# The scan's weighted keys made by ScalarE, one activation per head, instead of VectorE

## What was changed

The multiplication of the turned keys by their weights leaves VectorE's program, where it was one operation of 128x512 per step and direction, and enters ScalarE's as four Copy activations of 128x128, each with a scale per partition. In ScalarE's program they stand, for each direction, ahead of the Exp of that direction's `em`. The semaphore that announces `kw` becomes one that ScalarE raises.

```diff
-KIND_OF |= {name: "scan_ac" for name in "dec e end".split()}
+KIND_OF |= {name: "scan_ac" for name in "kw dec e end".split()}
...
-KIND_OF |= {name: "scan_ve" for name in "kw p h cell h_gated".split()}
+KIND_OF |= {name: "scan_ve" for name in "p h cell h_gated".split()}
...
+        def weigh_keys(s, d):
+            c = chunk_at(s, d)
+            ac.wait_ge(*at("k_turned", s, d))
+            if s:
+                ac.wait_ge(*at("added", s - 1, d))
+            for h in range(NH):
+                ins = ac.activation(kw[d][:, h, :], psum[4 * d + 1][:, blocks(h)], ACT.Copy, scale=t.COL[:, c, 16 + 4 * d + h:17 + 4 * d + h])
+            ins.then_inc(*up("kw", s, d))
+
         for s in range(STEPS):
             outputs = s >= 2
...
             for d in range(2):
                 c = chunk_at(s, d)
+                weigh_keys(s, d)
                 if outputs:
                     ac.wait_ge(*at("masked", s, d))
...
         for s in range(STEPS):
             outputs = s >= 2
             for d in range(2):
-                s_, t_ = psum[4 * d], psum[4 * d + 1]
-                c = chunk_at(s, d)
-                ve.wait_ge(*at("k_turned", s, d))
-                if s:
-                    ve.wait_ge(*at("added", s - 1, d))
-                wa = t.COL[:, c, 16 + 4 * d:20 + 4 * d].unsqueeze(2).to_broadcast([P, NH, P])
-                ve.tensor_tensor(kw[d][:, :, :], as_heads(t_), wa, ALU.mult).then_inc(*up("kw", s, d))
+                s_ = psum[4 * d]
                 if outputs:
                     ve.wait_ge(*at("k_by_q", s, d))
                     ve.wait_ge(*at("e", s, d))
```

## What the kernel has to compute

```python
def mlstm_scan(q, k, v, ig, fl, state):
    def step(carry, inp):
        c0, n0, m0 = carry
        ...
        s = jnp.einsum('bhjd,bhsd->bhjs', qc, kc) * jnp.exp(logw - m[..., None])
        dec = jnp.exp(inter - m)
        num = jnp.einsum('bhjs,bhsd->bhjd', s, vc) + dec[..., None] * jnp.einsum('bhjk,bhkv->bhjv', qc, c0)
        ...
        hc = num / jnp.maximum(jnp.abs(den), jnp.exp(-m))[..., None]
        ...
        wa = jnp.exp(a - m_new[..., None])
        dn = jnp.exp(tot + m0 - m_new)
        c_new = dn[..., None, None] * c0 + jnp.einsum('bhs,bhsk,bhsv->bhkv', wa, kc, vc)
        ...
        return (c_new, n_new, m_new), hc
```

## Where the time went without the edit

| | |
|---|---|
| time, median of 3 runs (lowest, highest) | 2025.15 us (2020.71, 2028.01) |
| the profiled execution's own time | 2030.66 us |
| its span in the trace | 2029.3 us |
| busy share of the span: TensorE, VectorE, ScalarE, GpSimd | 93%, 63%, 42%, 9% |
| in 283 to 356 us (steps 2 to 9 of the scan): busy us of 73 on TensorE, VectorE, ScalarE, GpSimd | 65.50, 64.44, 30.03, 35.02 |
| granted TensorE clock in that stretch | 1.00 |

### One profiled run, no edit

How to read it: one execution, slowest core, us unless ns; L and a number is a source line. 1 busy time by engine, 2 the same in 40 slices (tenths; PEclk the granted TensorE clock), 3 DMA queues, 4 the chain that set the end, 5 groups by cost and what they waited for, 6 DMA issues and landing times.

```text
span 2029.3 us, 21219 instructions
## 1 busy us (share of the span) xinstructions
PE 1890.7 (93%) x8528; PEld 1456.8 (72%) x8528; DVE 1271.0 (63%) x1530; ACT 846.1 (42%) x1102; POOL 182.2 (9%) x109
## 2 busy tenths in 40 slices
PE   5999698999999989948999999999959999999998
PEld 4454368478888878737888888887847888876786
DVE  4399448676222134376989889898961475974235
ACT  5221123313112121626888787878842223234210
POOL 0100024000000000000111111121100000300003
PEclk8999899999999999969999999999969999999999
DMA  9112110450111131447999999999961111110412
GB/s 359 66 46 90 58 42 2 149 175 21 61 33 63 38 125 69 171 180 301 373 402 385 384 399 386 402 383 394 365 213 58 42 42 42 42 42 21 153 55 83
DMA packets 99316, 340.63 MB, mean 168 GB/s; under 512 B 9169, under 2 KB 40885, under 8 KB 74642
## 3 DMA queue, kind: packets, MB, share of 16 engines
q1 hardware_dynamic: 88514, 312.44, 40.4%
q0 software_dynamic: 4608, 16.78, 3.2%
q10 hardware_dynamic: 6096, 10.05, 1.3%
HBM read 313.79 MB, written 25.21 MB: 167 GB/s over the span
## 4 chain that ended last, share of the span: by engine, by line
PE 71%; DVE 18%; DMA 4%; ACT 4%; issue 2%; SPq 0%; ACTq 0%; DVEq 0%
PE bank L961 5%; PE bank L963 5%; PE bank L962 5%; PE bank L1004 4%; DVE conv_acc L1765 4%; PE bank L1005 4%; PE bank L1006 4%; PE bank L735 4%; PE bank L736 4%; PE bank L737 4%; DVE expert_w_lo L2017 4%; DMA wslot<-in_experts 3%; PE bank L747 3%; PE bank L665 2%; PE bank L1145 2%
## 5 line engine op out<-in xcount | busy, mean ns | idle before, releaser
L2017 DVE TENSOR_TENSOR expert_w_lo<-wslot,expert_w_hi 128x2048 fp32r<-128x2048 f32 x192 | 431.2, 2283 | 21.4 <-ACT expert_w_hi L1426 21.2
L1426 ACT CAST expert_w_hi<-wslot 128x2048 fp32r<-128x2048 f32 x192 | 358.2, 1912 | 47.2 <-DMA wslot<-in_experts 46.9
L961 PE MATMUL bank<-expert_w_hi,expert_xT_hi 128*128 128x512 f32 x512 | 201.9, 394 | 5.4 <-DVE expert_xT_lo L2021 5.4
L963 PE MATMUL bank<-expert_w_hi,expert_xT_lo 128*128 128x512 f32 x512 | 200.3, 391 | 0.0
L962 PE MATMUL bank<-expert_w_lo,expert_xT_hi 128*128 128x512 f32 x512 | 200.1, 391 | 0.0
L1004 PE MATMUL bank<-XFT_hi,block_w_hi 128*128 128x512 f32 x416 | 170.9, 411 | 5.1 <-DVE block_w_lo L2060 3.7
L1005 PE MATMUL bank<-XFT_lo,block_w_hi 128*128 128x512 f32 x416 | 166.3, 400 | 0.0
L1006 PE MATMUL bank<-XFT_hi,block_w_lo 128*128 128x512 f32 x416 | 166.1, 399 | 0.0
L643 PE MATMUL bank<-XT,wslot 128*128 128x512 f32 (+1 forms) x320 | 124.7, 551 | 0.9 <-DVE COL L1781 0.9
L735 PE MATMUL bank<-XT_hi,slot_part 128*128 128x512 f32 x320 | 125.2, 391 | 0.0
L737 PE MATMUL bank<-XT_hi,slot_part 128*128 128x512 f32 x320 | 124.5, 389 | 0.0
(11 more groups left out here) (435 smaller groups left out, 3529.4 us busy)
## 6 DMA issues: line engine op xcount, KB each, us to landing
wslot<-in_experts SPq DMA_DIRECT2D x192, 1024.0 KB, 10.5
wslot<-in_w_in SPq DMA_DIRECT2D x16, 1024.0 KB, 5.2
FT<-in_w_ada SPq DMA_DIRECT2D x12, 1024.0 KB, 5.2
wslot<-in_w_in SPq DMA_DIRECT2D x4, 2048.0 KB, 13.3
wslot<-in_w_ada SPq DMA_DIRECT2D x3, 2048.0 KB, 15.4
x_rows<-in_x SPq DMA_DIRECT2D x8, 512.0 KB, 8.2
H<-in_w_ada SPq DMA_DIRECT2D x4, 1024.0 KB, 5.2
wslot<-ld_rows SPq DMA_DIRECT2D x2, 2048.0 KB, 12.6
```

The costliest lines, as they stand in the source:

```text
L961: pe.matmul(bank[:, :], x_hi[:, kk, :], t.e_hi[r][:, k, :], start=kk == 0, stop=False)
L963: mm = pe.matmul(bank[:, :], x_lo[:, kk, :], t.e_hi[r][:, k, :], start=False, stop=kk == KD - 1)
L1426: ac.copy(t.e_hi[r][:, :, :], e_raw[r]).then_inc(*up("e_hi", n))
L2017: ve.tensor_tensor(t.e_lo[r][:, :, :], e_raw[r], t.e_hi[r][:, :, :].bitcast(F32), ALU.subtract).then_inc(*up("e_lo", n))
```

## Expected

The prediction took VectorE and TensorE together to bound a scan step with outputs (9.35 us). Eight steps at 0.8 us give 6.4 us, the first about 1 us more, sum 7.4 us: 2032.5 us, range 2026.5 to 2039 us.

## On the chip

Change in run time: +0.31%.

With the change the kernel takes 2033.24 us (median of 8 runs, 2028.83 to 2037.11); the kernel before, in runs beside it, 2026.68 us (8 runs, 2020.71 to 2029.05). The ratio on record is 1.0031, with a 95% interval of 1.0018 to 1.0044: 0.31% slower, 6.3 us of 2026.68 us, with 3.6 to 8.9 us inside the interval. The profiled execution of the changed kernel took 2034.38 us, with a span of 2033.1 us. Busy time over the whole span moved as the edit says: VectorE from 1271.0 to 1258.2 us, ScalarE from 846.1 to 863.2 us.

What follows compares the result with a forecast made beforehand.

Steps and rivals of the forecast that it cites:

- Taking the multiplications from VectorE buys little: Scan step with outputs: two multiplications of 0.69 us leave VectorE, which would only wait longer for TensorE's numerators.
- The loss is direction 1's Exp behind late keys: ScalarE, scan steps with outputs: direction 1's Exp ends near 315.0 us, delaying VectorE's second denominators; 0.8 us per step.
- A Copy beside an Exp needs no table load: ScalarE: a Copy from PSUM already runs next to an Exp there without a table load.
- The first step costs about 1 us more than the others: First scan step with outputs: all sixteen ScalarE activations stand in a row, costing about 1 us more.
- The context steps hide the change: Scan steps on the context: the change is hidden behind value products.
- The sum, 7.4 us: Whole kernel: eight steps with outputs give 6.4 us, the first about 1 us more; 7.4 us lost.
- The way to the other side: ScalarE: Copies from PSUM pipeline so well that the loss per step falls to 0.2 us; time 2027 us, not slower.

## Afterwards

### Why the prediction was right

The change makes the kernel 0.31% slower, 2033.24 us against 2026.68 us, interval 0.18 to 0.44%. The main cause is shown: in each of the eight scan steps with outputs, VectorE's product for direction 1 waits for an Exp that ScalarE now runs behind direction 1's weighted keys (2.34 us of waiting in a step behind the first), and from the second of these steps on the keys to be weighted are there only 0.7 us after the previous step's last state. The period of a step rises from 9.35 to 9.95 us. With the weighted keys put behind the Exps on the same engine, and nothing else changed, the period is 9.32 us and the kernel takes 0.9989 of its time before [0.9977, 1.0001].

- *Taking the multiplications from VectorE buys little, since it would only wait longer for TensorE.* Right. With the weighted keys behind the Exps, VectorE is rid of two multiplications that held it 0.6 us each, and it waits 1.72 us per step for TensorE instead of 0.61 us; the period moves by 0.03 us. VectorE was busy 88% of this stage (64.44 of 73 us), but the multiplications stood in the 3.5 us from the last state to the second denominators, which TensorE bounds: it must turn direction 1's keys and multiply them by the queries before the numerators. The 5.8 us that VectorE then works without a wait are untouched.
- *The loss is direction 1's Exp behind late keys, about 0.8 us per step.* Right in its mechanism; its size, 0.8 us, was a third above the 0.6 us measured. The forecast took 2 x 1.28 = 2.56 us for the eight activations; they took 2.29 us. A set of four Copies spends 1.14 us and hands over to the Exps after 1.01 us, and the Exps overlap with what follows them. So the denominators of direction 0 start 4.13 us after the last state, not 4.35 us, against 3.5 us before: 0.6 us per step. With direction 1's keys alone on ScalarE the period was 9.99 us, with direction 0's alone 9.36 us.
- *A Copy beside an Exp needs no table load.* Right: in the scan each kernel shows one table load, of 1.28 us, in its first step, and none later in the scan, though Copies and Exps alternate in every step of the changed kernel. The Trainium skill says the same in "ScalarE: Activation LUTs", section "Table sets: the hidden batching unit": cheap functions such as copy lie in every set.
- *The first step costs about 1 us more than the others.* Right: it lost 12.17 - 10.59 = 1.58 us, 1.0 us more than the 0.6 us of a later step. There the keys of both directions are turned only as the step begins, ScalarE's sixteen activations stand in a row behind them (283.96 to 288.54 us), where before the change the first Exps started at 282.30 us, ahead of the turned keys (282.45 us).
- *The context steps hide the change.* Right: from the first turned keys of the context to those of the first step with outputs TensorE took 248.80 to 282.45 = 33.65 us before and 249.61 to 283.27 = 33.66 us after.
- *The sum, 7.4 us.* The trace has 1.58 + 7 x 0.60 = 5.8 us, of which TensorE hands on 5.2 us to the next stage; the mis-sized term is the 0.8 us per step. That the forecast of 2032.5 us comes within 1 us of the measured 2033.24 us is partly luck: the kernel before was 1.5 us slower beside the changed one (2026.68 us) than in the three runs that the forecast started from (2025.15 us), which makes up for most of a sum that was 1.6 us too large.
- *The way to the other side: Copies so quick that the loss per step falls to 0.2 us.* They were quicker than forecast, by 0.14 us per set of four, which was far from enough: the Exp ended 3.0 us after the last state, and this way needed it at 2.65 us (314.4 against 311.75 us).

What would have made the forecast better: the time of a row with several instructions is from the first start to the last end; what the next group waits is less, since they overlap. Before the change, four Exps followed by another activation already took 1.18 us and not 1.28 us (282.30 to 283.48 us).

The tempting other reading, that four activations of 1.14 us replace one operation of 0.69 us sixteen times and so cost 7.2 us, gives nearly the measured number and is wrong: with the activations at the same 1.14 us in another order the loss vanishes.

### What to carry to other kernels

When work moves to an engine with idle time, what counts is where it stands in that engine's order: an operation that waits for a late input holds up everything behind it, even work whose inputs were ready long before. Put the operation whose result is needed first, and whose inputs are ready first, ahead. And a busy share near 90% doesn't show that taking work from an engine shortens a loop: look for the wait that is left in each step, since work taken from the stretch ahead of it only lengthens that wait.

### What the runs showed of the hardware

Four Copies of 128x128 from PSUM with a scale per partition took 1.14 us from first start to last end, four Exps from SBUF with a bias per partition 1.28 us; one alone averages 369 and 412 ns in the changed kernel, so that neighbours overlap by about 0.11 to 0.12 us, an estimate from these numbers. In "ScalarE: Activation LUTs", section "What ACT_TABLE_LOAD costs", the Trainium skill gives about 280 ns + 0.833 ns per element for an activation with one pointer operand, and an overlap of about 93 ns between two back to back, which makes 387 ns for one of 128 elements and 1.27 us for four, estimates by that page. The traces agree: 369 to 412 ns for one, 1.28 us for four Exps, and somewhat less, 1.14 us, for four Copies.
